# A transformer layer in eight row tiles: the norm, the stores and the loads issued per 128-row part instead of per tile

## The chip, the cores and the metric

The kernel runs on the 8 cores of one Trainium2 chip. Each core holds one prompt of 4096 rows and 16 of the 128 single-row samples; the cores share nothing but the weights that they read. The metric is the device time in microseconds (us) of the slowest core. All times of the trace below are of that core (core 4), counted from the start of its span.

## The reference, cut to what matters

```python
def decoder_layer(x, ...):
    x = x + 0.5 * rms_norm(swiglu(rms_norm(x, g1pre), w_ffn1_in, w_ffn1_out), g1post)   # FFN1
    xn = rms_norm(x, gmpre)
    q_swa, k_swa, v_swa, q_mem, x_rnn, g_rnn = split(xn @ w_in)
    o = concat[window attention (8 heads, window 128, sinks) | attention to 256 memory rows
               | conv(4) and a gated linear recurrence]                                  # mixer
    x = x + rms_norm(o @ w_out, gmpost)
    x = x + 0.5 * rms_norm(swiglu(rms_norm(x, g2pre), w_ffn2_in, w_ffn2_out), g2post)   # FFN2
```

x is 4096 x 1024 a prompt, the inner width of an FFN is 2816. Everything comes in as float32; the matrix work is done in bf16.

## The kernel before

A prompt goes through the layer in 8 tiles of 512 rows (`n_ptiles`, `NT`); a tile is four parts ("subs", s = 0 to 3) of 128 rows, which lie in `x_res[:, s, :]`. A tile passes FFN1, the mixer and FFN2, one after the other; the 16 samples follow behind the last tile in the same way.

Each of the three stages begins with a **prenorm** (`prenorm_transpose`, L492 to L509) of the four subs. For one sub that is: ACT squares and sums the row (`junk<-x_res`), DVE and POOL make the factor of it (`small`), ACT scales (`xn<-x_res,small`), TensorE transposes in 8 matmuls (`psb<-ident,xn`), and 8 small DVE operations write the result into `xnT`. The stage's first matrix product reads all four subs of `xnT`.

Each stage ends with an **out loop** over the four subs: a group of matmuls (44 in an FFN, 16 in the mixer, 128x512 each) into a pair of PSUM banks, and `postnorm_residual` (L511): ACT squares the result (`junk<-ps`), DVE multiplies (`tmp<-ps,gpost`), DVE and POOL make the factor, and DVE adds to `x_res[:, s, :]`. Three pairs of banks go round.

The order is the program's. `Prog.add` puts each instruction at the end of its engine's list, and works out from the names it reads and writes which others it must wait for; each engine goes through its own list from the first to the last row and never takes a later row first. The transfers stand in the list of SP, so a transfer that waits holds up all behind it.

Weights: in tile 0 they come as float32 through two buffers (`stage`, 2 MB a load), ACT, DVE and POOL cast them in turn (`cast_op`), and SP stores the bf16 form to a scratch tensor; from tile 1 on (`switch_to_cached`) they are read from there. A piece of the first FFN matrix, a "slab" of 1 MB in bf16, has a place in a ring: 2 places in tile 0, 6 from then on. `wbig` holds by turns an FFN's second matrix and the two of the mixer (`load_mix_weights`). Small constants are loaded by SP at the start, each with a semaphore of its own.

A tile begins with one load of all its 2 MB of x (L964, `x_res<-x_prompt`) and ends with one store of them (L970, `y_prompt<-x_res`). Behind that store and that load stand, in the list of SP, the first slabs of the next FFN1.

Of the kernel before, what the change touches and what calls it, by code (L numbers as in the profile page):

```python
# [7 lines left out]
AF = mybir.ActivationFunctionType  # L8
ALU = mybir.AluOpType
# [187 lines left out]
def build(n_ptiles=8, do_sample=True, stop_after=None):  # L197
# [191 lines left out]
    def cst_key():  # L389
        cst_i[0] += 1  # L390
        return "cst%d" % cst_i[0]
# [11 lines left out]
                                            compare_op=ALU.is_ge, fill=0.0, base=0, channel_multiplier=1),  # L403
          reads=["ones_f", ("stage", 1)], writes=["mask_prev"])
    for i in range(4):
        dma_in_nc(gpre[:, i, :], ln_pre[i].rearrange("(k p) -> p k", p=128), [("gpre", i)], cst_key())
    for i in range(3):
        dma_in(gpost[i][:], ln_post[i].partition_broadcast(128), [("gpost", i)], cst_key())
    for c in range(2):
        dma_in_nc(convw[:, c, :], conv_w[:, c * 128:(c + 1) * 128].rearrange("j p -> p j"), [("convw", c)], cst_key())  # L410
    for i, src in enumerate([conv_b, rg_ba, rg_bx, rg_lambda]):
        dma_in_nc(rgc[:, i, :], src.rearrange("(c p) -> p c", p=128), [("rgc", i)], cst_key())
# [5 lines left out]
    dma_in(sink_raw[:], swa_sinks.rearrange("(a h) -> a h", a=1), ["sink_raw"], cst_key())  # L418
# [16 lines left out]
    for gi, wsrc in enumerate([rg_wa, rg_wx]):  # L435
        for c in range(2):
            for l in range(2):
                dma_in(stv[l * 64:(l + 1) * 64, gi, c, l * 64:(l + 1) * 64], wsrc[2 * c + l], [("stage", 0)], "stage_wbd%d%d%d" % (gi, c, l))
    copy("pool", wbd[:], stv, [("stage", 0)], ["wbd"])
    stage_ring.i = 1  # L440

# [46 lines left out]
    def rstd_from_ss(ss_ap, ss_name, c1, c2, pn):  # L488
        v, vn = small_next("v")
        r, rn = small_next("r")  # L490
        ts("dve", v[0:pn], ss_ap[0:pn], c1, c2, ALU.mult, ALU.add, [ss_name], [vn])
        tt("pool", r[0:pn], v[0:pn], neg_half[0:pn], ALU.pow, [vn, "neg_half"], [rn])  # L492
        return r, rn

    def prenorm_transpose(src_sub, src_names, nsub, pn, gi, dstT, dst_name_fn):
        for s in range(nsub):
            ss, ssn = small_next("ss")
            act(junk[0:pn], src_sub(s), AF.Square, [src_names[s]], [ssn, "junk"], accum=ss[0:pn])
            r, rn = rstd_from_ss(ss, ssn, 1.0 / D, EPS, pn)
            xn, xnn = xn_ring.next()  # L500
            act(xn[0:pn], src_sub(s), AF.Copy, [src_names[s], rn], [xnn], scale=r[0:pn])
            k = psb_next()
            for kc in range(8):
                P.add("pe", (lambda k, kc, xn: lambda h: h.transpose(out=psb[:, k, kc * 128:kc * 128 + pn], in_=xn[0:pn, kc * 128:(kc + 1) * 128],  # L504
                                                                   identity=ident[0:pn, 0:pn]))(k, kc, xn),
                      reads=[xnn, "ident"], writes=[("psb", k)])
# [17 lines left out]
    def ffn(fi, gi_pre, gi_post, n, nsub, pn):  # L524
        prenorm_transpose(lambda s: x_res[0:pn, s, :], [("x", s) for s in range(nsub)], nsub, pn, gi_pre, xnT,
                          lambda s: ("xnT", s))
        xnT_names = [("xnT", s) for s in range(nsub)]
        win = w_ffn_in[fi]
        wout = w_ffn_out[fi]
        for j in range(6):  # L530
            c0 = j * 512
            w = min(512, DFF - c0)
            nch = w // 128
            for part in range(2):
                wsl, wsn = wsr[0].next()
                src = win[:, part * DFF + c0: part * DFF + c0 + w].rearrange("(k p) f -> p k f", p=128)
                piece("f%ds%dp%d" % (fi, j, part), src, 8, w, wsl[:, :, 0:w], [wsn] + wslab_claim(wsn))
# [16 lines left out]
        for s in range(nsub):  # L554
# [61 lines left out]
    def mixer_prompt(ti, last):  # L616
        n = NT
        prenorm_transpose(lambda s: x_res[:, s, :], [("x", s) for s in range(4)], 4, 128, 1, xnT, lambda s: ("xnT", s))
# [124 lines left out]
        for s in range(4):  # L743
# [197 lines left out]
    def switch_to_cached():  # L941
# [96 lines left out]
```

How the kernel before makes its waits and increments, by code:

```python
    def emit_engine(self, e, handle, sems, dma_sems):  # L137
        for ins in self.lists[e]:
            w_eng, w_dma = ins.waits
            for se, d in w_eng.items():
                handle.wait_ge(sems[se], d.tok_val)
            for k, v in w_dma.items():
                handle.wait_ge(dma_sems[k], v)
            r = ins.fn(handle)
            if ins.is_dma:
                r.then_inc(dma_sems[ins.dma_key], 16)
            elif ins.needs_inc:
                r.then_inc(sems[e], 1)
        if e == "sp":
            done = set()
            for ins in self.final_dma:
                if ins.dma_key in done:
                    continue
                done.add(ins.dma_key)
                handle.wait_ge(dma_sems[ins.dma_key], self.dma_count[ins.dma_key] * 16)
```

## Time and profile before

| what | value |
|---|---|
| time, median of 3 runs (lowest to highest) | 4562.91 us (4554.8 to 4739.45) |
| time of the profiled execution | 4562.99 us |
| its span on the slowest core | 4561.4 us |
| spans of the eight cores | 4518.1 to 4561.4 us |
| TensorE busy (matmuls) | 2648.9 us, 58% of the span |
| DVE, ACT, POOL busy | 1422.0, 944.1, 216.1 us (31, 21, 5%) |
| mean granted TensorE clock | 0.750 of 2.4 GHz |
| DMA | 497.51 MB, 109 GB/s on average |
| chain that ended last, by engine | PE 50%, DVE 19%, DMA 11%, issue 7%, ACT 7% |

A busy share is a mean over stages that differ. To see what a stage is worth, one looks at the stretch between two stages: when TensorE's last matmul of the one ends, when its first of the next begins, and which instructions stand between them in the chain of waits.

### The profile page before, as it was taken

What the parts mean: (1) busy time and instruction counts of PE and PEld (TensorE: products, weight loads), DVE (VectorE), ACT (ScalarE), POOL (GpSimd) and SP (SyncE); (2) the same over time, 40 slices, a digit from 0 to 9 for tenths busy, and PEclk for the clock granted to TensorE, in tenths of its full rate; (3) what the DMA queues carried; (4) which work ended last, traced back from release to release, by engine and by line L of the source; (5) the groups of instructions that cost most, each with busy time, mean ns of one, the idle gap of its engine ahead of it and who ended that gap; (6) DMA issues with size and microseconds to landing.
All of it is one profiled execution on the core that took longest, in us unless ns stands there. A gap on an engine that the chain in (4) does not pass through costs nothing.

```text
span 4561.4 us, 39224 instructions; the slowest of 8 cores (4518.1 to 4561.4 us)
## 1 busy us (share of the span) xinstructions
PE 2648.9 (58%) x12996; PEld 1213.8 (27%) x13204; DVE 1422.0 (31%) x2594; ACT 944.1 (21%) x1443; POOL 216.1 (5%) x437
## 2 busy tenths in 40 slices
PE   2634465844785395727594477539573759448332
PEld 1211122411332142313241133214231324113221
DVE  1125321253123522262225412352226222442131
ACT  2212321123112311122112311221112211231101
POOL 1000000000000000000000000000000000000130
PEclk8766677966987597858796698759785879669555
DMA  5943294320343024402232033302340223122738
GB/s 155 285 144 117 78 294 148 117 77 28 121 138 106 0 97 146 150 0 97 98 112 87 21 120 145 106 0 97 143 153 0 97 93 113 36 74 107 248 58 153
DMA packets 229174, 497.51 MB, mean 109 GB/s; under 512 B 41602, under 2 KB 150946, under 8 KB 194386
## 3 DMA queue, kind: packets, MB, share of 16 engines
q1 hardware_dynamic: 228978, 495.00, 34.1%
q8 instruction: 110, 1.80, 0.2%
q14 instruction: 86, 0.70, 0.1%
HBM read 437.04 MB, written 60.04 MB: 109 GB/s over the span
## 4 chain that ended last, share of the span: by engine, by line
PE 50%; DVE 19%; DMA 11%; issue 7%; ACT 7%; POOL 2%; SPq 2%; DVEq 1%; ACTq 0%; POOLq 0%
PE ps L354 48%; DVE rd L385 8%; DVE xnT L371 5%; ACT xn L364 2%; DVE gT L367 2%; PE psb L504 2%; DMA stage<-w_ffn_in 2%; DMA stage<-w_ffn_out 2%; DMA x_res<-x_prompt 2%; POOL small L367 2%; DMA y_prompt<-x_res 1%; ACT L364 1%; DVE tmp L367 1%; DMA xr<-state_conv 1%; SPq L471 1%
## 5 line engine op out<-in xcount | busy, mean ns | idle before, releaser
L354 PE MATMUL ps<-wbig,gT 128*128 128x512 bf16 (+1 forms) x3376 | 780.5, 391 | 181.3 <-DVE gT L367 88.6
L364 ACT ACTIVATE gT<-ps 128x512 bf16<-128x512 f32 (+2 forms) x706 | 372.0, 537 | 1734.4 <-PE ps L354 1729.9
L354 PE MATMUL ps<-xnT,stage 128*128 128x512 bf16 (+1 forms) x3528 | 692.9, 353 | 32.4 <-DMA stage<-scr_f0s4p 5.2
L354 PE MATMUL ps<-xnT,wslab 128*128 128x512 bf16 (+2 forms) x2696 | 611.2, 386 | 140.3 <-DVE xnT L371 63.4
L367 DVE TENSOR_TENSOR gT<-ps,gT 128x512 bf16<-128x512 f32 (+1 forms) x396 | 251.2, 634 | 1129.6 <-PE ps L354 1126.5
L504 PE MATMUL psb<-ident,xn 128*128 128x128 bf16 (+1 forms) x808 | 100.2, 302 | 776.9 <-ACT xn L364 776.9
L354 PEld LDWEIGHTS ps<-wbig,gT 128*128 128x128 bf16 (+1 forms) x3432 | 339.4, 99 | 622.2 <-issue 240.9
L354 PEld LDWEIGHTS ps<-xnT,stage 128*128 128x128 bf16 x3584 | 320.3, 99 | 400.6 <-issue 30.5
L385 DVE RECIPROCAL rd<-ps 64x256 f32<-64x256 f32 (+2 forms) x256 | 348.5, 1361 | 163.7 <-PE ps L354 147.3
L354 PEld LDWEIGHTS ps<-xnT,wslab 128*128 128x128 bf16 x2768 | 266.4, 104 | 479.3 <-issue 229.0
L371 DVE TENSOR_SCALAR xnT<-psb,gpre 128x128 bf16<-128x128 bf16 (+1 forms) x808 | 228.1, 282 | 408.3 <-PE psb L504 330.8
L367 DVE TENSOR_TENSOR tmp<-ps,gpost 128x1024 f32<-128x1024 f32 (+1 forms) x99 | 121.2, 1224 | 563.5 <-ACT junk L364 561.1
L504 PEld LDWEIGHTS psb<-ident,xn 128*128 128x128 bf16 (+1 forms) x808 | 76.7, 136 | 806.6 <-issue 806.6
L364 ACT ACTIVATE junk<-ps 128x1024 bf16<-128x1024 f32 (+1 forms) x99 | 101.3, 1023 | 784.8 <-PE ps L354 784.8
L367 POOL TENSOR_TENSOR small<-small,neg_half 128x1 f32<-128x1 f32 (+1 forms) x200 | 109.5, 547 | 2914.6 <-DVE small L373 2914.6
L354 PE MATMUL ps<-xnT,wbig 128*128 128x512 bf16 (+1 forms) x848 | 186.0, 381 | 66.7 <-DVE wbig L379 27.3
L354 PE MATMUL ps<-gT,vaug 128*128 128x256 bf16 (+1 forms) x316 | 93.0, 349 | 192.5 <-DVE gT L367 147.6
L364 ACT ACTIVATE xn<-x_res,small 128x1024 bf16<-128x1024 f32 (+1 forms) x99 | 113.6, 1147 | 363.9 <-POOL small L367 363.9
L354 PE MATMUL ps<-gT 64*128 64x256 bf16 (+1 forms) x380 | 59.3, 309 | 203.6 <-DVE gT L367 147.6
L376 DVE SCALAR_TENSOR_TENSOR x_res<-tmp,small,x_res 128x1024 f32<-128x1024 f32 (+1 forms) x99 | 127.1, 1284 | 79.7 <-POOL small L367 79.7
L364 ACT ACT_TABLE_LOAD x83 | 106.5, 1283 | 187.8 <-PE ps L354 168.4
L364 ACT ACTIVATE junk<-x_res 128x1024 bf16<-128x1024 f32 (+1 forms) x99 | 103.4, 1044 | 182.7 <-DMA x_res<-x_prompt 159.2
(101 smaller groups left out, 1083.4 us busy)
## 6 DMA issues: line engine op xcount, KB each, us to landing
stage<-w_ffn_in SPq DMA_DIRECT2D x20, 2048.0 KB, 16.1
wbig<-scr_f0o SPq DMA_DIRECT2D x40, 1024.0 KB, 12.1
wbig<-scr_f1o SPq DMA_DIRECT2D x40, 1024.0 KB, 11.5
wbig<-scr_wmi SPq DMA_DIRECT2D x24, 1024.0 KB, 9.7
stage<-w_ffn_out SPq DMA_DIRECT2D x10, 2048.0 KB, 15.2
x_res<-x_prompt SPq DMA_DIRECT2D x8, 2048.0 KB, 9.9
y_prompt<-x_res SPq DMA_DIRECT2D x8, 2048.0 KB, 7.9
wslab<-scr_f0s0p SPq DMA_DIRECT2D x16, 1024.0 KB, 13.2
```

Of the source, the lines that this page charges most:

```text
L354: P.add("pe", lambda h: h.matmul(out, lhsT=lhsT, rhs=rhs, start=start, stop=stop), reads=reads, writes=writes)
L364: P.add("act", lambda h: h.activation(out=out, in_=in_, func=func, **kw), reads=reads, writes=writes)
L367: P.add(eng, lambda h: h.tensor_tensor(out=out, in0=in0, in1=in1, op=op), reads=reads, writes=writes)
L371: P.add(eng, lambda h: h.tensor_scalar(out=out, in0=in0, scalar1=s1, scalar2=None, op0=op0), reads=reads, writes=writes)
L376: P.add("dve", lambda h: h.scalar_tensor_tensor(out=out, in0=in0, scalar=scalar, in1=in1, op0=op0, op1=op1), reads=reads, writes=writes)
L385: P.add("dve", lambda h: h.reciprocal(out=out, in_=in_), reads=reads, writes=writes)
L471: P.add("sp", lambda h: h.dma_start(out=dst_ap, in_=scratch[pid]), reads=[("scr", pid)], writes=dst_names, dma_key=("ld",) + tuple(dst_nam ...
L504: P.add("pe", (lambda k, kc, xn: lambda h: h.transpose(out=psb[:, k, kc * 128:kc * 128 + pn], in_=xn[0:pn, kc * 128:(kc + 1) * 128], ident ...
```

## The change

`prenorm_transpose` is cut into a function for one sub, `prenorm_sub`. The out loops of the prompt's stages run through `out_loop`, which calls for each sub the group, then `postnorm_residual`, then, for the sub before it, `after_sub`; that is the prenorm of the next stage, and at the end of a tile also the store of the sub to `y_prompt` and the load of the next tile's sub into the same place. The first five slabs of the next FFN1 (and of FFN2, two in tile 0) are asked for earlier in the list of SP. The small constants are loaded from ACT's list, with one semaphore, each behind the one before.

```diff
+    def dma_cst(dst, src, names, nonc=False):
+        ...
+            P.add("act", lambda h: h.dma_start(out=dst, in_=src), writes=list(names) + ["cst_chain"], dma_key="cst")
...
     for i in range(4):
-        dma_in_nc(gpre[:, i, :], ln_pre[i].rearrange("(k p) -> p k", p=128), [("gpre", i)], cst_key())
+        dma_cst(gpre[:, i, :], ln_pre[i].rearrange("(k p) -> p k", p=128), [("gpre", i)], nonc=True)
...
-                dma_in(stv[l * 64:(l + 1) * 64, gi, c, l * 64:(l + 1) * 64], wsrc[2 * c + l], [("stage", 0)], "stage_wbd%d%d%d" % (gi, c, l))
+                dma_cst(stv[l * 64:(l + 1) * 64, gi, c, l * 64:(l + 1) * 64], wsrc[2 * c + l], [("stage", 0)])
...
+    def out_loop(nsub, pn, group, gi_post, half_factor, after_sub):
+        for s in range(nsub):
+            pk = group(s)
+            postnorm_residual(pk, s, pn, gi_post, half_factor)
+            if after_sub is not None and s >= 1:
+                after_sub(s - 1)
+        if after_sub is not None:
+            after_sub(nsub - 1)
...
+    def prefetch_slabs(fi, count):
+        order = [(j, part) for j in range(6) for part in range(2)]
+        for (j, part) in order[:count]:
+            prefetched[(fi, j, part)] = load_slab(fi, j, part)
...
+        if before_out is not None:
+            before_out()
+
+        def group(s):
             pk = pair()
...
-            postnorm_residual(pk, s, pn, gi_post, True)
+            return pk
+        out_loop(nsub, pn, group, gi_post, True, after_sub)
...
         load_mix_weights()
+        if at_start is not None:
+            at_start()
...
-            postnorm_residual(pk, s, 128, 1, False)
+            return pk
+        out_loop(4, 128, group, 1, False, after_sub)
...
+    def pre_sub(gi):
+        return lambda s: prenorm_sub(s, x_res[:, s, :], ("x", s), 128, gi, xnT, ("xnT", s))
+
     for ti in range(n_ptiles):
-        if ti == 1:
-            switch_to_cached()
         t0 = ti * NT
-        dma_in(x_res[:], x_prompt[t0:t0 + NT, :].rearrange("(s p) d -> p s d", p=128), [("x", s) for s in range(4)], "xld")
-        ffn(0, 0, 0, NT, 4, 128)
...
-        dma_out(y_prompt[t0:t0 + NT, :].rearrange("(s p) d -> p s d", p=128), x_res[:], [("x", s) for s in range(4)], "yst")
+        last = ti == n_ptiles - 1
+        npf = 2 if ti == 0 else 5
+        if ti == 0:
+            for s in range(4):
+                dma_in(x_res[:, s, :], x_prompt[t0 + s * 128:t0 + (s + 1) * 128, :], [("x", s)], ("xld", s))
+            for s in range(4):
+                pre_sub(0)(s)
+        ffn(0, 0, 0, NT, 4, 128, do_pre=False, after_sub=pre_sub(1))
+        mixer_prompt(ti, last, do_pre=False, after_sub=pre_sub(2), at_start=lambda: prefetch_slabs(1, npf))
+
+        def after2(s, t0=t0, last=last):
+            dma_out(y_prompt[t0 + s * 128:t0 + (s + 1) * 128, :], x_res[:, s, :], [("x", s)], ("yst", s))
+            if not last:
+                dma_in(x_res[:, s, :], x_prompt[t0 + NT + s * 128:t0 + NT + (s + 1) * 128, :], [("x", s)], ("xld", s))
+                pre_sub(0)(s)
+        def before2(ti=ti):
+            if ti == 0:
+                switch_to_cached()
+            prefetch_slabs(0, 5)
+        ffn(1, 2, 2, NT, 4, 128, do_pre=False, after_sub=after2, before_out=before2 if (not last or do_sample) else None)
```

ACT's list from the out loop of FFN1 in tile 1 to the first product of the mixer, before (`junk,small<-ps` is the square of a group's result, `sem_pe` the wait for the group's last matmul):

```order
L364 ACTIVATE junk,small<-ps 128x1024 [waits sem_pe,sem_act] x4
L364 ACTIVATE junk,small<-x_res 128x1024 [waits sem_dve,sem_act]
L364 ACTIVATE xn<-x_res,small 128x1024 [waits sem_pool]
L364 ACTIVATE junk,small<-x_res 128x1024 [waits sem_dve,sem_act]
L364 ACTIVATE xn<-x_res,small 128x1024 [waits sem_pool]
```

and with the change:

```order
L370 ACTIVATE junk,small<-ps 128x1024 [waits sem_pe,sem_act] x2
L370 ACTIVATE junk,small<-x_res 128x1024 [waits sem_dve,sem_act]
L370 ACTIVATE xn<-x_res,small 128x1024 [waits sem_pool]
L370 ACTIVATE junk,small<-ps 128x1024 [waits sem_pe,sem_act]
L370 ACTIVATE junk,small<-x_res 128x1024 [waits sem_dve,sem_act]
L370 ACTIVATE xn<-x_res,small 128x1024 [waits sem_pool]
L370 ACTIVATE junk,small<-ps 128x1024 [waits sem_pe,sem_act]
L370 ACTIVATE junk,small<-x_res 128x1024 [waits sem_dve,sem_act]
L370 ACTIVATE xn<-x_res,small 128x1024 [waits sem_pool]
L370 ACTIVATE junk,small<-x_res 128x1024 [waits sem_dve,sem_act]
L370 ACTIVATE xn<-x_res,small 128x1024 [waits sem_pool]
```

The prenorm of sub 0 moved from behind the fourth square to behind the second, that of sub 1 to behind the third, that of sub 2 to behind the fourth.

TensorE's list at the same place, before:

```order
L354 MATMUL ps<-wbig,gT 128x512 x176
L504 MATMUL psb<-ident,xn 128x128 x32
L354 MATMUL ps<-xnT,wbig 128x512 x96
L354 MATMUL ps<-wbig,xnT 128x128 x32
L354 MATMUL ps<-gT 128x256 x4
```

and with the change:

```order
L360 MATMUL ps<-wbig,gT 128x512 x88
L509 MATMUL psb<-ident,xn 128x128 x8
L360 MATMUL ps<-wbig,gT 128x512 x44
L509 MATMUL psb<-ident,xn 128x128 x8
L360 MATMUL ps<-wbig,gT 128x512 x44
L509 MATMUL psb<-ident,xn 128x128 x16
L360 MATMUL ps<-xnT,wbig 128x512 x96
```

The first 8 transposes moved to between the second and the third group of 44, the next 8 to between the third and the fourth.

SP's list at the end of tile 1, before (`scr_f0s` are slabs of the next FFN1):

```order
L471 DMA wbig<-scr_f1o 128x2048
L351 DMA y_prompt<-x_res 128x4x1024 [waits sem_dve]
L342 DMA x_res<-x_prompt 128x4x1024 [waits dsem_35]
L471 DMA wslab<-scr_f0s0p 128x4096 [waits sem_pe,dsem_36]
L471 DMA wslab<-scr_f0s0p 128x4096 [waits sem_pe,dsem_37]
```

and with the change:

```order
L477 DMA wbig<-scr_f1o 128x2048
L477 DMA wslab<-scr_f0s0p 128x4096 [waits sem_pe,dsem_17]
L477 DMA wslab<-scr_f0s0p 128x4096 [waits sem_pe,dsem_18]
L477 DMA stage<-scr_f0s1p 128x4096 [waits sem_pe,dsem_19]
L477 DMA stage<-scr_f0s1p 128x4096 [waits sem_pe,dsem_20]
L477 DMA stage<-scr_f0s2p 128x4096 [waits sem_pe,dsem_21]
L357 DMA y_prompt<-x_res 128x1024 [waits sem_dve]
L342 DMA x_res<-x_prompt 128x1024 [waits dsem_22]
L357 DMA y_prompt<-x_res 128x1024 [waits sem_dve]
L342 DMA x_res<-x_prompt 128x1024 [waits dsem_23]
```

Five slabs moved ahead of the store and the load of x, and these come in four pairs, each load behind its own store.

## Rows read from the trace of the kernel before

**Rows 1.** Windows: us, busy PE PEld DVE ACT POOL (instructions), clock, DMA share, GB/s

```profile
1394.80:1426.00 31.20, 4.06 (x34) 3.23 (x34) 11.90 (x39) 9.97 (x14) 2.74 (x5) 0.58 0.89 260
```

**Rows 2.** Timeline, FFN1 to mixer: start, us, engine, operation, count [idle before, releaser]

```profile
1394.96 1.02 ACT L364 ACTIVATE junk<-ps 128x1024 bf16<-128x1024 f32 x1 [8.38 <-PE ps L354]
1398.26 1.28 DVE L376 SCALAR_TENSOR_TENSOR x_res<-tmp,small,x_res 128x1024 f32<-128x1024 f32 x1 [0.80 <-POOL small L367]
1400.40 1.15 ACT L364 ACTIVATE xn<-x_res,small 128x1024 bf16<-128x1024 f32 x1 [3.08 <-POOL small L367]
1401.69 1.01 PE L504 MATMUL psb<-ident,xn 128*128 128x128 bf16 x8 [6.88 <-ACT xn L364]
1419.47 1.15 ACT L364 ACTIVATE xn<-x_res,small 128x1024 bf16<-128x1024 f32 x1 [4.26 <-POOL small L367]
1426.00 14.17 PE L354 MATMUL ps<-xnT,wbig 128*128 128x512 bf16 x54 [4.12 <-DVE xnT L371]
```

**Rows 3.** Windows, the clock after a pause and at a stage's start

```profile
1278.30:1282.00 3.70, 3.68 (x9) 1.32 (x9) 0.00 (x0) 0.34 (x1) 0.00 (x0) 0.50 0.02 4
1282.00:1286.00 4.00, 4.00 (x16) 1.66 (x15) 0.00 (x0) 0.86 (x2) 0.00 (x0) 0.81 0.00 0
1399.00:1401.60 2.60, 0.00 (x0) 0.00 (x0) 0.61 (x2) 1.20 (x2) 0.55 (x1) 0.62 1.01 240
```

**Rows 4.** Chain of waits, the mixer's out loop to FFN2: start, us, what

```profile
1560.44 8.55 PE ps L354 x32
...
1606.72 12.97 PE ps L354 x49
```

**Rows 5.** Chain of waits, FFN2 to the next tile's FFN1

```profile
1232.77 7.37 DMA y_prompt<-x_res
1240.19 10.30 DMA x_res<-x_prompt
1250.58 1.16 ACT junk L364 x2
...
1278.32 13.32 PE ps L354 x49
...
1291.70 10.74 PE ps L354 x49
```

**Rows 6.** DMA issues in the first 35 us: count, size, median us to landing

```profile
tmp<-mem_prompt SPq DMA_DIRECT2D x2, 512.0 KB, 4.5
...
stage<-rg_wa SPq DMA_DIRECT2D x4, 16.0 KB, 2.0
...
gpre<-ln_ffn_pre SPq DMA_DIRECT2D x2, 4.0 KB, 3.9
convw<-conv_w SPq DMA_DIRECT2D x2, 2.0 KB, 8.8
```

**Rows 7.** Timeline of the start: the memory's prenorm and the first x

```profile
34.66 1.06 ACT L364 ACTIVATE junk<-tmp 128x1024 bf16<-128x1024 f32 x1 [15.04 <-DMA tmp<-mem_prompt]
...
57.07 0.45 SPq L342 DMA_DIRECT2D x_res<-x_prompt  x1
...
66.74 1.06 ACT L364 ACTIVATE junk<-x_res 128x1024 bf16<-128x1024 f32 x1 [9.00 <-DMA x_res<-x_prompt]
```

**Rows 8.** Tile 0: ACT's first mixer work, FFN2's second slab, its fifth (timelines)

```profile
361.30 3.22 ACT L364 ACTIVATE gT<-ps 128x512 bf16<-128x512 f32 x6
...
371.17 3.75 SPq L479 DMA_DIRECT2D stage<-w_ffn_in  x1
...
534.62 9.25 PE ps L354 x31
...
561.30 0.38 SPq L479 DMA_DIRECT2D stage<-w_ffn_in  x1
```

**Rows 9.** Page: DMA issues of the whole span; chain of waits: the last tile's store

```profile
stage<-w_ffn_in SPq DMA_DIRECT2D x20, 2048.0 KB, 16.1
...
4205.53 7.92 DMA y_prompt<-x_res
```

More of the change, by code:

```diff
@@ L345, in dma_in_nc @@
         P.add("sp", lambda h: h.dma_start(out=dst, in_=src, allow_slow_non_contiguous=True), writes=names, dma_key=key)
+    def dma_cst(dst, src, names, nonc=False):
+        if nonc:
+            P.add("act", lambda h: h.dma_start(out=dst, in_=src, allow_slow_non_contiguous=True), writes=list(names) + ["cst_chain"], dma_key="cst")
+        else:
+            P.add("act", lambda h: h.dma_start(out=dst, in_=src), writes=list(names) + ["cst_chain"], dma_key="cst")
     def dma_out(dst, src, names, key, nonc=False):
@@ L417, in build @@
     memset("pool", sink_full[:], 0.0, ["sink_full"])
-    dma_in(sink_raw[:], swa_sinks.rearrange("(a h) -> a h", a=1), ["sink_raw"], cst_key())
+    dma_cst(sink_raw[:], swa_sinks.rearrange("(a h) -> a h", a=1), ["sink_raw"])
     act(sink_exp[:], sink_raw[:], AF.Exp, ["sink_raw"], ["sink_exp"])
@@ L493, in rstd_from_ss, with prenorm_sub @@
         return r, rn
+    def prenorm_sub(s, src, src_name, pn, gi, dstT, dst_name):
+        ss, ssn = small_next("ss")
+        act(junk[0:pn], src, AF.Square, [src_name], [ssn, "junk"], accum=ss[0:pn])
+        r, rn = rstd_from_ss(ss, ssn, 1.0 / D, EPS, pn)
+        xn, xnn = xn_ring.next()
+        act(xn[0:pn], src, AF.Copy, [src_name, rn], [xnn], scale=r[0:pn])
+        k = psb_next()
+        for kc in range(8):
+            P.add("pe", (lambda k, kc, xn: lambda h: h.transpose(out=psb[:, k, kc * 128:kc * 128 + pn], in_=xn[0:pn, kc * 128:(kc + 1) * 128],
+                                                               identity=ident[0:pn, 0:pn]))(k, kc, xn),
+                  reads=[xnn, "ident"], writes=[("psb", k)])
+        for kc in range(8):
+            ts("dve", dstT[:, kc, s * 128:s * 128 + pn], psb[:, k, kc * 128:kc * 128 + pn], gpre[:, gi, kc:kc + 1], None, ALU.mult, None,
+               [("psb", k), ("gpre", gi)], [dst_name])
@@ L495, in prenorm_transpose @@
     def prenorm_transpose(src_sub, src_names, nsub, pn, gi, dstT, dst_name_fn):
         for s in range(nsub):
[L497 to L506, printed above, removed]
@@ L507, in prenorm_transpose @@
-            for kc in range(8):
-                ts("dve", dstT[:, kc, s * 128:s * 128 + pn], psb[:, k, kc * 128:kc * 128 + pn], gpre[:, gi, kc:kc + 1], None, ALU.mult, None,
-                   [("psb", k), ("gpre", gi)], [dst_name_fn(s)])
+            prenorm_sub(s, src_sub(s), src_names[s], pn, gi, dstT, dst_name_fn(s))
+    def out_loop(nsub, pn, group, gi_post, half_factor, after_sub):
[6 more added lines that the diff above has]
+            after_sub(nsub - 1)
@@ L522, in postnorm_residual, with slab_src, load_slab, ffn @@
         stt(x_res[0:pn, s, :], tmp[0:pn], r[0:pn], x_res[0:pn, s, :], ALU.mult, ALU.add, [tmpn, rn, ("x", s)], [("x", s)])
-    def ffn(fi, gi_pre, gi_post, n, nsub, pn):
-        prenorm_transpose(lambda s: x_res[0:pn, s, :], [("x", s) for s in range(nsub)], nsub, pn, gi_pre, xnT,
-                          lambda s: ("xnT", s))
+    prefetched = {}
+    def slab_src(fi, j, part):
+        c0 = j * 512
+        w = min(512, DFF - c0)
+        return w_ffn_in[fi][:, part * DFF + c0: part * DFF + c0 + w].rearrange("(k p) f -> p k f", p=128), w
+    def load_slab(fi, j, part):
+        src, w = slab_src(fi, j, part)
+        wsl, wsn = wsr[0].next()
+        piece("f%ds%dp%d" % (fi, j, part), src, 8, w, wsl[:, :, 0:w], [wsn] + wslab_claim(wsn))
+        return wsl, wsn
+    def prefetch_slabs(fi, count):
+        order = [(j, part) for j in range(6) for part in range(2)]
+        for (j, part) in order[:count]:
+            prefetched[(fi, j, part)] = load_slab(fi, j, part)
+    def ffn(fi, gi_pre, gi_post, n, nsub, pn, do_pre=True, after_sub=None, before_out=None):
+        if do_pre:
+            prenorm_transpose(lambda s: x_res[0:pn, s, :], [("x", s) for s in range(nsub)], nsub, pn, gi_pre, xnT,
+                              lambda s: ("xnT", s))
         xnT_names = [("xnT", s) for s in range(nsub)]
-        win = w_ffn_in[fi]
         wout = w_ffn_out[fi]
         for j in range(6):
-            c0 = j * 512
-            w = min(512, DFF - c0)
+            w = min(512, DFF - j * 512)
             nch = w // 128
             for part in range(2):
-                wsl, wsn = wsr[0].next()
-                src = win[:, part * DFF + c0: part * DFF + c0 + w].rearrange("(k p) f -> p k f", p=128)
-                piece("f%ds%dp%d" % (fi, j, part), src, 8, w, wsl[:, :, 0:w], [wsn] + wslab_claim(wsn))
+                if (fi, j, part) in prefetched:
+                    wsl, wsn = prefetched.pop((fi, j, part))
+                else:
+                    wsl, wsn = load_slab(fi, j, part)
                 for fl in range(nch):
@@ L553, in ffn @@
             piece("f%do%d" % (fi, pc), src, nf, D, wv[:, f0:f0 + nf, :], [("wbig", f0 + i) for i in range(nf)])
-        for s in range(nsub):
+        if before_out is not None:
+            before_out()
+        def group(s):
             pk = pair()
@@ L614, in mem_kv_prompt, with mixer_prompt @@
             act(mkT[:, cm, :], ps[:, b, 0:256], AF.Copy, [PSN(b)], ["mkT"])
-    def mixer_prompt(ti, last):
+    def mixer_prompt(ti, last, do_pre=True, after_sub=None, at_start=None):
         n = NT
-        prenorm_transpose(lambda s: x_res[:, s, :], [("x", s) for s in range(4)], 4, 128, 1, xnT, lambda s: ("xnT", s))
+        if do_pre:
+            prenorm_transpose(lambda s: x_res[:, s, :], [("x", s) for s in range(4)], 4, 128, 1, xnT, lambda s: ("xnT", s))
         xnT_names = [("xnT", s) for s in range(4)]
         load_mix_weights()
+        if at_start is not None:
+            at_start()
         def proj(col0, evac):
@@ L742, in mixer_prompt, with group @@
         om_names = [OMN(i) for i in range(8)]
-        for s in range(4):
+        def group(s):
             pk = pair()
```

14 lines of the change are left out of this document (4 added, 10 removed).

## The prediction

> **What bounds the kernel now.** I read the page first. TensorE is busy 58% of the span, and the other engines less, so what counts is when TensorE stands still. The windows by stage of one middle tile (1278 to 1774 us) show where: the two FFNs run without a break, and the time goes between the stages. The chain of waits and the timeline then show what stands there.
>
> From FFN1's last matmul to the mixer's first there are 31.2 us, in which TensorE has 4 us of work [rows 1]. The timeline shows a ladder [rows 2]: the last group ends about 0.15 us before ACT's square at 1394.96, so at 1394.8; the factor and the addition end 4.7 us later (1398.26 + 1.28); `xn` of sub 0 starts at 1400.40; the transposes come after 6.88 us without work and take 1.01. `xn` of sub 3 starts at 1419.47, so each further sub costs (1419.47 - 1400.40) / 3 = 6.4 us: scaling, transposes, eight DVE operations and the next factor follow one another. From the mixer's out loop to FFN2 the chain has 1606.72 - 1560.44 = 46.3 us, of which the first two groups are 8.55 [rows 4]. From FFN2 to the next FFN1 the same ladder waits first for the store of x (7.37) and its load (10.30) [rows 5]; TensorE's last matmul ended 4.8 us before the store, at 1228.0, so it is 50.3 us.
>
> The clock matters too. After about 5 us without matmuls the granted clock falls, to a mean of 0.62 in 1399 to 1401.6, and a stage starts at 0.50, with 9 matmuls in 3.7 us, then 16 in 4 us [rows 3]. The first 49 matmuls of a stage take 12.97 or 13.32 us where 49 later take 10.74 [rows 4, 5]: a restart costs 2.2 to 2.6 us, I take 2.4. A later 128x512 matmul is 10.74 / 49 = 0.219 us.
>
> **FFN1 to mixer.** The order of ACT's list decides this. The prenorm of sub 0 stands behind the square of group 1's result, which waits for group 1's last matmul, and its transposes stand on TensorE between groups 1 and 2. So TensorE ends group 1, then waits through square, addition, factor and `xn`: the rungs that [rows 2] shows behind the last group, 6.88 + 1.01 = 7.9 us. DVE agrees: the factor of sub 0 stands behind the addition of sub 1. Group 2 cannot start, as its matmuls stand behind the transposes. The same comes after group 2. Behind group 3 come sub 2 and sub 3, two rungs fewer than the four of today: 31.2 - 2 x 6.4 = 18.4. Together 7.9 + 7.9 + 18.4 = 34.2 against 31.2, so 3.0 more. And groups 2 and 3 start at half clock, two restarts of 2.4: 4.8. **7.8 more a tile, 8 tiles: +62.**
>
> The mixer's weights (five loads, issued as today when FFN1's last matmul ends) are now needed 12.8 us sooner. I cost that at nothing, since their stretch moves 260 GB/s [rows 1] and the 3.7 MB that the first product wants need about 14 us of the 18.4; a slower transfer would show here.
>
> **Mixer to FFN2.** Groups 0 and 1 take 8.55 as today. Then pause 7.9, group 2 (16 matmuls from half clock: 9 in 3.7 us and 7 at the 4.0 / 16 of the next window, 5.4), pause 7.9, group 3 5.4, then 18.4: 53.6 against 46.3. **7.3 more a tile: +58.** Here the four groups were already ahead of DVE, so nothing of what is overlapped had been on the path.
>
> **FFN2 to the next FFN1**, seven times. Store and load of one sub are 512 KB each. The trace has no such store; its bounds are the 2.0 of a 16 KB transfer [rows 6] and the 7.37 of four times the size [rows 5]. A quarter of the difference above 2.0 gives 3.3. A load of 512 KB takes 4.5 [rows 6]. Pair: 7.8, between 4.0 and 17.7. Sub 0 is final 4.7 after group 0, that is 9.6 - 4.7 = 4.9 us before group 1 ends (44 x 0.219 = 9.6), so it is back 2.9 us after that end, and DVE is free for its factor only at 4.7: hidden, the pause stays 7.9. After group 2 there is more slack. Sub 3 is on the path: 4.7 + 7.8, then what lies today from the landing to the first matmul without three rungs, (1278.32 - 1250.5) - 19.1 = 8.7, gives 21.2. Sum 7.9 + 7.9 + 21.2 + 4.8 for two restarts = 41.8 against 50.3. **8.5 less, seven times: -60.** The slabs asked for earlier bring nothing here: today they land under the four rungs. With the pair at 4.0 the end is bounded by sub 2's DVE work (18.4), 2.8 less a tile; the other bound is a rival below.
>
> A rule of the Trainium skill speaks against this split: "DMA: Bandwidth & Descriptors", section "Measured (HBM→SBUF, 128 partitions, SWDGE, issued from GpSimd)", asks for at least 1 MiB a transfer. The trace agrees in so far as four loads of 4.5 in a row would be 18.0 where one of 2 MB took 10.3. The fit that the page gives, for another way of issuing, makes a 512 KB transfer 3.2 us (an estimate), the pair 6.4 and the whole sum 10 us lower.
>
> **The start.** Today the constants are issued without waiting, and ACT squares the memory's first row at 34.66 [rows 7]. Now 22 transfers stand in ACT's list, each waiting for the one before, and that square stands behind them all. Eight small ones land after 2.0, the four `gpre` after 3.9 [rows 6]; three `gpost` of 512 KB I take at 4.5, the sinks at 2.0, and the six strided ones, smaller than `gpre`, at 2.0 to 3.9, middle 2.7. 16 + 15.6 + 13.5 + 2 + 16.2 = 63, with 3 for the first issue and ACT's own work 66: 31 later. The first x then needs 4.5 instead of 66.74 - 57.07 = 9.7. **+26**, between +7 (all at 2.0) and +63 (the six at the 8.8 that they took behind others). SP, now free of the constants, gains nothing, as its next work waits for the memory's result.
>
> **Tile 0.** Two slabs of FFN2 are now cast in front of the mixer's work. The second is asked for at 371.17, lands 16.1 later by the page's median, at 387.3, and its cast stands on ACT ahead of the work that today starts at 361.30 [rows 8, 9]: 26 later. FFN2, whose weights arrive slower than it uses them, gets a start: its fifth slab's load goes out behind the casts of slabs that are there already, some 19 us after FFN2 begins (two slabs of 32 matmuls, 9.3 and 7.0, and a cast of 2 to 3) instead of 561.30 - 534.62 = 26.7: 7 less. **+19**, between 0 and +26.
>
> **The samples** no longer wait for the last store, 7.9 [rows 9], and five slabs (5.2 MB, 20 us at the 260 GB/s of [rows 1]) are there already; today's FFN1 of the samples waits for its loads. Between 8 and 28, middle **-18**.
>
> **Sum.** 62 + 58 - 60 + 26 + 19 - 18 = +87 on the profiled execution's 4563 (span 4561.4, and the median of the runs is the same): **4650 us, 1.9% more.** A measurement of this kernel tells about 2% from no change, that is 4654.
>
> **The rivals.** *The overlap works as written on the label*: no pause, each prenorm under the next group. Per tile 18.4 for 31.2, 8.55 + 7.0 + 18.4 for 46.3, 21.2 for 50.3, with +27 for the rest: 4563 - 102 - 99 - 204 + 27 = 4185. Against it stands the order of ACT's list.
>
> *The pauses cost no clock.* Then 4.8 x 8 + 3.8 x 8 + 4.8 x 7 = 102 are not lost: 4548. For it: a pause is one rung, not four. Against it: the fall after 5 us in [rows 3], inside a pause of 6.88.
>
> *The transfers of x meet the prefetch.* At the end of a tile five slabs of 1 MB are asked for just ahead of the first store. If a pair takes the 17.7 of the large ones, sub 0 is back 12.8 after group 1's end; from there to the end of the transposes is 8.7 less the 4.1 of [rows 2] = 4.6, a pause of 17.4 instead of 7.9; sub 3's end becomes 31.1 instead of 21.2. 19.4 more, seven times: 4786. From a pair of about 8.4 on the result is over 2%. For it: the load of x today shares the queues too and takes 10.30. Against it: the slabs wait for places freed while FFN2's first half runs, a group and more before the first store.
>
> *The start and tile 0 are free*, since other work covers them: 4605.
>
> **How the numbers follow.** My sum 0.54, with a range of its own of 4605 to 4695, a little more of it below 4654 than above (0.29 and 0.25); overlap works 0.06; no clock lost 0.10; transfers meet 0.17; start free 0.13. Faster by over 2%: 0.06. Within 2%: 0.29 + 0.10 + 0.13 = 0.52. Slower: 0.25 + 0.17 = 0.42. For 8 in 10 the range runs from 4565 to 4735; outside lie the overlap, half of the clock case and the upper half of the transfers.
>
> **What would show it.** In the profile after: TensorE idle about 6.9 us before the transposes that follow groups 1 and 2, released by ACT's `xn`; the next group of 44 taking some 12 us; about 18 us from group 3 to the mixer, 21 to the next FFN1; ACT's first square near 66 us. I am wrong if the groups run on without a pause, if the clock stays at 1.0 through it, or if ACT is released by x_prompt's load after groups 1 and 2.

## The result and the profile after

The changed kernel takes **4636.72 us** (median of ten runs), the kernel before in the same comparison 4569.64 us: **1.0149 times as long, 95% interval 1.0129 to 1.0169**. The prediction was 4650 us. Where a time below has no interval, it is that of the executions in which the granted clock was the same on all eight cores (of e10, which had none, that of the slowest core of the half whose clock was as in those), since in some executions one half of the chip runs at a lower clock, of the kernel before as of the changed one. The profiled execution has a span of 4634.2 us, 72.8 more than before.

The first row of the page of the changed kernel:

```profile
span 4634.2 us, 39328 instructions; the slowest of 8 cores (4612.1 to 4634.2 us)
```

**The pause.** The timeline from FFN1 to the mixer in the middle tile answers [rows 2] (columns as there):

```profile
1441.87 1.02 ACT L370 ACTIVATE junk<-ps 128x1024 bf16<-128x1024 f32 x1 [8.38 <-PE ps L360]
...
1448.67 1.01 PE L509 MATMUL psb<-ident,xn 128*128 128x128 bf16 x8 [6.95 <-ACT xn L370]
...
1460.52 1.02 ACT L370 ACTIVATE junk<-ps 128x1024 bf16<-128x1024 f32 x1 [11.99 <-PE ps L360]
...
1467.31 1.01 PE L509 MATMUL psb<-ident,xn 128*128 128x128 bf16 x8 [6.95 <-ACT xn L370]
...
1468.55 11.37 PE L360 MATMUL ps<-wbig,gT 128*128 128x512 bf16 x43 [0.22 <-issue]
...
1498.49 1.91 PE L360 MATMUL ps<-xnT,wbig 128*128 128x512 bf16 x4 [4.08 <-DVE xnT L377]
```

Before, the transposes stood behind the last group; now they stand behind groups 1 and 2, and TensorE waits 6.95 us for each (6.88 in [rows 2]). ACT squares the group's result first and gets to `xn` some 5.5 us later. After group 3 the mixer starts 1498.49 - 1479.9 = 18.6 us later (forecast 18.4); it is released by `xnT`, so the mixer's weights are not late, as the prediction took it.

**The tile's end.** The chain of waits from FFN2 to the next FFN1 answers [rows 5]:

```profile
1783.79 1.12 ACT junk L370 x2
...
1790.52 1.01 PE psb L509 x8
...
1792.61 9.37 PE ps L360 x41
...
1808.84 1.01 PE psb L509 x8
...
1810.07 11.29 PE ps L360 x43
...
1826.16 2.62 DMA y_prompt<-x_res
1828.84 3.53 DMA x_res<-x_prompt
...
1840.83 12.55 PE ps L360 x49
```

The same two pauses; only the last sub's store and load are on the path, 6.15 us for both where the kernel before waits 17.7.

**The clock.** Windows of that stretch (columns as in [rows 1]; the granted clock is the third figure from the end, 1.00 for 2.4 GHz and 0.50 for 1.2):

```profile
1786.00:1788.00 2.00, 0.00 (x0) 0.00 (x0) 1.20 (x3) 0.98 (x2) 0.55 (x1) 0.62 0.00 0
1791.50:1793.00 1.50, 1.28 (x4) 0.45 (x3) 1.03 (x4) 0.00 (x0) 0.00 (x0) 0.50 0.48 156
1793.00:1795.00 2.00, 2.00 (x10) 0.94 (x9) 1.24 (x5) 0.00 (x0) 0.00 (x0) 0.93 0.37 145
1804.00:1806.00 2.00, 0.00 (x0) 0.00 (x0) 1.20 (x3) 0.53 (x2) 0.55 (x1) 1.00 0.00 0
1806.00:1808.00 2.00, 0.00 (x0) 0.00 (x0) 0.77 (x2) 0.45 (x1) 0.55 (x1) 0.74 0.21 84
1812.00:1814.00 2.00, 2.00 (x6) 0.70 (x5) 0.78 (x3) 0.00 (x0) 0.00 (x0) 0.56 0.07 29
```

TensorE stands still from 1783.7 and from 1802.0. In the first pause the clock is at 0.62 between 2 and 4 us in, and back at 0.93 when the next group has worked for some 2 us. In the second it is still at 1.00 there, falls to 0.74 later, and is still at 0.56 between 2 and 4 us into the group. So both groups behind a pause start at half clock. The fall "after about 5 us" that the prediction read in [rows 3] is that of one pause; in the first pause here the clock has fallen before 4 us.

**The start and tile 0.** Chain of waits over the first 70 us, then ACT's first square (timeline; 34.66 in [rows 7]):

```profile
1.07 6.52 DMA gpre<-ln_ffn_pre
7.67 7.91 DMA gpre<-ln_mix_pre
15.64 2.70 DMA gpre<-ln_ffn_pre
...
50.04 2.01 DMA stage<-rg_wa
```

```profile
64.79 1.06 ACT L370 ACTIVATE junk<-tmp 128x1024 bf16<-128x1024 f32 x1 [14.62 <-DMA stage<-rg_wx]
```

The 22 transfers follow one another, as forecast. At the end of tile 0 the chain shows what it shows in no other tile: the first store and the first load are late, behind a slab of the prefetch:

```profile
767.72 9.82 DMA stage<-scr_f0s1p
778.49 8.64 DMA y_prompt<-x_res
787.19 4.62 DMA x_res<-x_prompt
```

### The profile page after: what moved, and what is told of

Read it like the earlier page. It is cut to its first block, busy times and chain, and to the rows that moved or that the text cites. A ratio compares the mean times of both kernels' runs of the same rounds, so it can differ in the third digit from the quotient of the medians.

```text
span 4634.2 us, 39328 instructions; the slowest of 8 cores (4612.1 to 4634.2 us)
## 1 busy us (share of the span) xinstructions
PE 2712.6 (59%) x12996; PEld 1231.0 (27%) x13204; DVE 1422.4 (31%) x2594; ACT 950.6 (21%) x1443; POOL 217.1 (5%) x437
## 4 chain that ended last, share of the span: by engine, by line
PE 51%; DVE 17%; DMA 11%; issue 8%; ACT 7%; POOL 2%; SPq 2%; DVEq 1%; ACTq 0%; POOLq 0%
PE ps L360 49%; DVE rd L391 7%; DMA stage<-w_ffn_in 3%; ACT xn L370 2%; DVE gT L373 2%; DVE xnT L377 2%; PE psb L509 2%; POOL small L373 2%; DVE tmp L373 2%; DMA stage<-w_ffn_out 2%; ACT junk L370 1%; ACT L370 1%; SPq L477 1%; DMA x_res<-x_prompt 1%; DVE rgbuf L382 1%
## 5 line engine op out<-in xcount | busy, mean ns | idle before, releaser
L360 PE MATMUL ps<-wbig,gT 128*128 128x512 bf16 (+1 forms) x3376 | 861.6, 418 | 188.3 <-DVE gT L373 88.6
L360 PE MATMUL ps<-xnT,wslab 128*128 128x512 bf16 (+2 forms) x2696 | 601.1, 382 | 156.7 <-DVE xnT L377 63.0
L360 PEld LDWEIGHTS ps<-wbig,gT 128*128 128x128 bf16 (+1 forms) x3432 | 361.2, 106 | 675.3 <-issue 352.5
L360 PE MATMUL ps<-xnT,wbig 128*128 128x512 bf16 (+1 forms) x848 | 184.9, 380 | 100.7 <-ACT gT L370 33.1
L360 PEld LDWEIGHTS ps<-xnT,wbig 128*128 128x128 bf16 x864 | 81.8, 104 | 202.0 <-issue 124.3
## 6 DMA issues: line engine op xcount, KB each, us to landing
stage<-w_ffn_in SPq DMA_DIRECT2D x20, 2048.0 KB, 16.1
wbig<-scr_f0o SPq DMA_DIRECT2D x40, 1024.0 KB, 11.7
stage<-w_ffn_out SPq DMA_DIRECT2D x10, 2048.0 KB, 15.6
```

Of the source, the lines that this page charges most:

```text
L360: P.add("pe", lambda h: h.matmul(out, lhsT=lhsT, rhs=rhs, start=start, stop=stop), reads=reads, writes=writes)
```

## The experiments

The theory: (a) the pauses come from the order of the engines' lists, ACT's above all, (b) each also costs clock, (c) the start pays for the chain of constants, (d) tile 0 for its two slabs, and (e) the split of the transfers gains at the tile's end. The rivals are those of the prediction.

**e4: the order of ACT's list.** Square, factor and scaling of sub s-1 come ahead of the postnorm of sub s:

```diff
 for s in range(nsub):
     pk = group(s)
-    postnorm_residual(pk, s, ...)
-    if s >= 1: after_sub(s - 1)
+    if s >= 1: f = prenorm_front(x_res[:, s - 1, :], ...)   # square, factor, xn
+    postnorm_residual(pk, s, ...)
+    if s >= 1: prenorm_back(s - 1, f, ...)                  # transposes, xnT
```

> The changed kernel with the prenorm cut in two: squares, factor and scaling of part s-1 stand ahead of the postnorm of part s in the lists of ACT, DVE and POOL, so they need not wait for group s; transposes and the eight DVE operations stay behind it. Theory (list order alone makes the pauses): in the FFNs the transposes follow the group without a pause; FFN1 to mixer has one tail of about 15 us and no restart: 22 less a tile than changed; mixer to FFN2, where ACT and DVE need over 8 us a part and a group 3.5, 9 less; FFN2 to the next FFN1, where part s-1 comes back from memory only 1.5 us after group s ends, 4 to 5 less. 174 + 71 + 32 = 277 less: 4360. Rival (something else holds TensorE there, banks or the transfers): the pauses of 6.9 us stay or only change their releaser, and the time stays above 4560.

Measured: 4401.71 us, **0.9634 of the kernel before (0.9612 to 0.9656)**. Its chain of waits from FFN1 to the mixer has no pause, and a new wait (the second fence is the timeline at its end):

```profile
1385.60 9.50 PE ps L360 x44
1395.09 0.54 PE psb L512 x8
1395.63 9.51 PE ps L360 x44
...
1408.68 12.35 DMA wbig<-scr_wmi
1421.27 18.94 PE ps L360 x79
```

```profile
1416.24 3.02 DVE L377 TENSOR_SCALAR xnT<-psb,gpre 128x128 bf16<-128x128 bf16 x8 [3.31 <-PE psb L512]
...
1421.27 22.61 PE L360 MATMUL ps<-xnT,wbig 128*128 128x512 bf16 x96 [5.14 <-DMA wbig<-scr_wmi]
```

In the middle tile, from the first product of one stage to that of the next, FFN1 to the mixer takes 132.8 us (-21.6 against the changed kernel's 154.4, -22 expected), the mixer to FFN2 181.8 (-6.3, -9 expected), FFN2 to the next FFN1 150.5 (-3.7, -4.5 expected). (a) holds: the same work in another order, and the pause is gone where nothing else is late. The run moves rows in the lists of ACT, DVE and POOL together, so it does not single out ACT's. In all 4360 was expected: each stretch gave a little less than that, tile 0 gave 24 us instead of 35, and the samples lost 3.4. In the mixer the group takes 3.5 us and the norms of a sub on ACT and DVE 9.4, so that there they set the pace. What is late next in FFN1 is the mixer's weights: they can only be loaded when the last group no longer reads `wbig`. The mixer starts 16.1 us after that group's end; the last sub's `xnT` is written 2.0 us before that (1416.24 + 3.02), so the wait for the weights is worth 2.0 of the 16.1.

**e5: the clock alone.** The pauses stay; 28 products without use keep TensorE at work in them:

```diff
 pk = group(s)
+if 1 <= s < nsub - 1:
+    for i in range(28):     # into the bank that the next group overwrites
+        mm(ps[:, nb, :], ident[:, 0:pn], sink_full[:, 0:512], True, True, ...)
 postnorm_residual(pk, s, ...)
```

> The changed kernel, with 28 more products of 128x512 on TensorE behind groups 1 and 2 of every out loop (their result is overwritten at once by the next group), so that TensorE works through most of each pause of 6.9 us. Everything else is as in the changed kernel, the pauses included. Theory (each pause also costs a restart from a lower clock): the transposes still come 6.9 us after the group's end, but the group behind them runs at full clock: the 44 matmuls behind a pause in the FFNs take 9.6 instead of 10.4 (group 2) and 11.3 to 11.7 (group 3), the 16 of the mixer 3.5 instead of 5.1 to 5.6. That is about 3.2 a tile in FFN1, 4 in the mixer and 2.7 in seven tiles' FFN2: 8 x 3.2 + 8 x 4 + 7 x 2.7 = 77, so about 4560. Rival (the time behind a pause is not the clock's but the refilling of TensorE's queue and the loads of weights, or the filling delays the transposes): 4630 or more.

Measured: **0.995 of the kernel before (0.9909 to 0.9992)**, and 4517.7 to 4525.1 us, some 115 less than the changed kernel. The kernel before, timed beside each of the two, was itself some 14 us faster here, which leaves about 100. Timeline of TensorE (core 1) and a window in the pause:

```profile
1406.58 6.21 PE L360 MATMUL ps<-sink_full,ident 128*128 128x512 bf16 x28
1413.69 0.61 PE L509 MATMUL psb<-ident,xn 128*128 128x128 bf16 x8 [0.90 <-ACT xn L370]
1414.13 9.66 PE L360 MATMUL ps<-wbig,gT 128*128 128x512 bf16 x44
```

```profile
1408.00:1410.00 2.00, 2.00 (x11) 0.88 (x9) 1.28 (x2) 1.16 (x3) 0.46 (x1) 1.00 0.00 0
```

The transposes come as late as before (6.9 us after the group), but at 1.00: transposes and group take 10.1 us instead of 11.7 and 12.6 in FFN1 and of 11.5 and 12.5 in FFN2, and 4.1 instead of 6.4 and 6.6 in the mixer. That is 12.6 a tile of the 13.1 by which tiles 1 to 6 are shorter (482.9 against 496.1). (b) holds, and its rival falls. More work made the kernel faster: the expected 77 left out that the transposes run at half clock too (6 x 0.4 a tile, about 18). Of the rest, 13.0 lie in the samples, in whose out loops nothing was filled, so they are not the clock's.

**e1, e7: the constants.** In e1 `dma_cst` issues on SP again, as before the change. In e7 it stays on ACT without the chain:

```diff
-P.add("act", ..., writes=list(names) + ["cst_chain"], dma_key="cst")
+P.add("act", ..., writes=names, dma_key=cst_key())
```

> The changed kernel with one part undone: the 22 constants are loaded from SP's list again, each with its own semaphore, as before the change. Theory (the chain of 22 transfers in ACT's list delays the first FFN by its whole length): the memory's first square goes back from 64.8 to about 35 us, the first FFN from 119.9 to about 90 to 94, and 26 us of the 4637 are gone: 4611. Rival (the start is hidden under the arrival of tile 0's weights, which come later than they are used): the first FFN starts earlier, but the second tile's start moves by less than 10 us: over 4627.

> The changed kernel, with the 22 constants still in ACT's list ahead of its first square, but without the wait of each for the one before. Theory (the chain costs the start, 28 us, and not the place in ACT's list): as with the constants on SP, 4618 with 5 to either side, and the first square near 35 to 40 us instead of 64.8. Rival (it is ACT's list, in which the square of the memory stands behind 22 issues whatever they wait for): about 4634, first square at 55 us or later.

Measured: e1 4618.4 us, 1.0113 of the kernel before (1.0084 to 1.0142), 7 above what was expected; e7 4621.97 us in one execution (no ratio). The interval of e1 overlaps that of the changed kernel, so it is the timeline that shows the gain: tile 0's FFN1 starts at 91.85 instead of 119.87, and its FFN2 27.8 sooner, so the gain is not hidden. The first square in e1 and in e7 (timelines of ACT):

```profile
36.81 1.06 ACT L370 ACTIVATE junk<-tmp 128x1024 bf16<-128x1024 f32 x1 [17.02 <-DMA tmp<-mem_prompt]
```

```profile
42.73 1.06 ACT L371 ACTIVATE junk<-tmp 128x1024 bf16<-128x1024 f32 x1 [13.98 <-DMA stage<-rg_wx]
```

So of the 28 us between 36.81 and 64.79 the chain has 22 and the place in ACT's list 6; 2 more lie between e1 and the kernel before (34.66). (c) holds for the larger part. Of the 28 gained at the start 17.3 are left at the end of e1's profiled span; 7 of the difference are lost over tiles 1 to 6, about 1 a tile. That was not followed further: the cores of one execution differ by 22 us, and each profile is of its slowest.

**e2: tile 0 without the two slabs.**

```diff
-npf = 2 if ti == 0 else 5
+npf = 0 if ti == 0 else 5
```

> The changed kernel without the two slabs of FFN2 that tile 0 loads and casts ahead of the mixer's work; all else as changed. Theory (the casts stand on ACT and POOL ahead of the mixer's evacuations and wait for transfers that land late, and FFN2 gives little of it back): tile 0 from the start of FFN1 to the start of FFN2 gets 26 to 30 us shorter, FFN2 of tile 0 2 to 8 us longer, in all 20 to 28 less: 4609 to 4617. Rival (the head start pays for itself in FFN2): within 8 us of 4637.

Measured: 4622.14 us, 1.0121 of the kernel before (1.0102 to 1.0141). The first product of tile 0's FFN2, in the changed kernel and in e2 (timelines of TensorE; FFN1 starts at 119.87 and 119.23):

```profile
604.18 16.08 PE L360 MATMUL ps<-xnT,wslab 128*128 128x512 bf16 x62 [3.66 <-DVE xnT L377]
```

```profile
570.40 9.43 PE L360 MATMUL ps<-xnT,wslab 128*128 128x512 bf16 x32 [3.28 <-DVE xnT L377]
```

FFN1 to FFN2 of tile 0 is 33.1 shorter, FFN2 to the next tile 6.9 longer. The slabs cost 33 and give 7 back: (d) holds by these rows. The totals alone would not tell, as the intervals of e2 and of the changed kernel overlap: of the 26 gained in tile 0, 16.3 are left at the end of the profiled span, and 4609 to 4617 was expected.

**e3, e8, e9, e10: the transfers.** In e3 the four prenorms stand behind the out loop, as before the change; e8 adds e1 and e2; e9 is e8 without the prefetch; e10 is e8 with one store and one load for the whole tile:

```diff
 for s in range(nsub):                        # e3
     pk = group(s)
     postnorm_residual(pk, s, ...)
-    if s >= 1: after_sub(s - 1)
+    dma_fn(s)                                # store and load of sub s
+for s in range(nsub): pre_fn(s)              # prenorms
...
-    prefetch_slabs(0, 5)                     # e9, and npf = 0 in every tile
```

> The changed kernel with one part undone: the prenorms of the four parts stand behind the out loop again, as before the change, while the stores and loads of x stay per part inside the loop and the slabs stay prefetched. Theory (each prenorm inside the loop stops TensorE for a rung of 7.9 us and restarts its clock, and only the split of the transfers gains): FFN1 to mixer 6.7 us less a tile, mixer to FFN2 7.4 less, FFN2 to the next FFN1 6.6 less, since there the four rungs now begin right behind the last group, 31 us instead of 57 less two groups: 54 + 59 + 46 = 159 less, 4478, below the kernel before. Rival (the loss lies in the start, tile 0 and the traffic of the prefetch, not in the order): within 30 us of 4637, and the gap between FFN2 and FFN1 stays near 50 us because the transfers of x still end last.

> The transfer part of the change alone: stores and loads of x part by part and the prefetch, with the prenorms behind the out loop as in the kernel before, the constants on SP as before, and no slabs ahead in tile 0. Theory (these two cost 28 and 26 at the start and are given back in part): 4466 - 28 - 26 = 4412, with some 10 lost later tile by tile; that is 3.4% under the kernel before, all of it from the boundaries (7 x 20) and the samples (16). Rival (the transfers at the boundary gain only together with what the start loses, since weights then come later): 4450 or more.

> The transfer part of the change without its prefetch: stores and loads of x part by part, prenorms behind the out loop, constants as before, and every slab loaded where its FFN uses it. Theory (what the boundary gains comes from the split of the transfers, and the slabs asked for earlier bring nothing there, as the prediction put it): the boundary stays at 147 us as in the kernel with split and prefetch, and only the samples lose what the prefetch gave them, 16: 4401 + 16 = 4417 with 10 to either side. Rival (the gain at the boundary needs the slabs, since without the long wait for x they come too late): the first slab lands 10 or more after the last transposes, 7 x 10 = 70 more, 4480 or above.

> The prefetch of the change alone: slabs asked for ahead of the mixer's work and of FFN2's out loop (none in tile 0's mixer), prenorms behind the out loop, constants as before, and one store and one load of 2 MB behind the last group, as before the change. Theory (the prefetch brings nothing at the boundaries, only the samples' 16): 4562 - 16 = 4546 with 12 to either side, boundary 166 us. Rival (the prefetch carries part of the boundaries' 20 a tile): 4500 or less.

Measured: e3 4468.33 us in one execution (no ratio). e8 4402.87 us, **0.9668 of the kernel before (0.9653 to 0.9683)**. e9 4423.67 and 4426.1 us (no ratio). e10 4531 to 4542 us, in line with 4546 (no ratio). The tile's end in the chains of e8 and of e10 (core 2):

```profile
1678.63 1.12 ACT junk L370 x2
...
1685.35 1.03 PE psb L509 x8
...
1704.59 1.03 PE psb L509 x8
1708.99 6.07 PE ps L360 x17
```

```profile
1794.06 6.57 DMA y_prompt<-x_res
1800.70 9.61 DMA x_res<-x_prompt
...
1837.73 62.35 PE ps L360 x282
```

In e8 no transfer is on the path: sub 0 has been back for long, and the three others come back while the rungs run. From FFN2 to FFN1 it takes 147.0 us; 147.0 in e9, without prefetch; 162.1 to 164.0 in tiles 2 to 6 of e10 (core 2), with prefetch and whole transfers; 163.0 to 166.4 before, from core to core (means of tiles 1 to 6). (e) holds, and the gain is the split's: e9 has all of it without the prefetch, e10 with the prefetch none that stands out of the spread of the cores. e9's span is 23.7 longer than e8's: 9.2 of it are there when tile 2 begins, the rest comes with the samples. As totals the two cannot be compared, since the kernel before was slower beside e9 too (4572.79 to 4587.16) than beside e8 (4549.56 to 4561.38). What did not come as expected: e3 to e8 saves 65.7, where e1 and e2 alone saved 17.3 and 16.3 in their profiles. By stretches, 27.1 of the 65.7 lie at the start and 28.5 in tile 0, as priced, and 9.9 in the samples.

**e6: all together.** Constants on SP, no slabs in tile 0, e4's order in FFN1, the mixer's prenorms behind its loop, and at the tile's end a lag of two subs, so that a load has one more group to come back:

```diff
-ffn(0, ..., after_sub=pre_sub(1))
-mixer_prompt(..., after_sub=pre_sub(2), ...)
-ffn(1, ..., after_sub=after2, ...)
+ffn(0, ..., after_sub=(None, 1, 1))              # lag 1
+mixer_prompt(..., after_sub=(None, 2, 4), ...)   # behind the loop
+ffn(1, ..., after_sub=(after2, 0, 2), ...)       # lag 2
```

> All that the runs before pointed to in one kernel: the constants on SP's queue, no slabs ahead in tile 0, square, factor and scaling of the prenorm one sub ahead of the postnorm in FFN1's out loop (lag 1), the prenorms of the mixer behind its whole out loop, and a lag of two subs at the tile's boundary, so that the load of x has a group more. Theory (the gains stand in different stretches and add): from the 4399 of the kernel with the prenorm ahead, -28 for the constants and -26 for tile 0 as measured one by one; FFN2 starts 12.0 sooner in each of 8 tiles (from the last mixer group the end without pauses is 182.4 - 188.1 from the mixer's start in the one, 181.8 in the other, so about nothing there, if the mixer's ladder of four rungs stays): about 0 to -40; at the boundary, -4 to -11 a tile. Sum about 4250 to 4330. Rival (what starts sooner waits later for weights, as tile by tile some of the gain of the single runs was lost): 4370 or more.

Measured: 4230.0 and 4230.7 us, **0.929 of the kernel before (0.927 to 0.931)**, 20 below the expected range. The middle tile takes 450.3 us (e4: 465.2): FFN1 to the mixer 132.4, the mixer to FFN2 180.2, FFN2 to the next FFN1 137.8. Its chain, FFN1 to the mixer and FFN2 to the next FFN1:

```profile
1312.87 0.54 PE psb L512 x8
1313.41 9.51 PE ps L360 x44
...
1326.54 11.78 DMA wbig<-scr_wmi
1338.56 11.64 PE ps L360 x44
```

```profile
1626.14 9.51 PE ps L360 x44
1635.79 1.12 ACT junk L370 x2
...
1645.64 1.03 PE psb L512 x8
...
1656.48 23.71 PE ps L360 x101
```

With the lag of two the tile's end has no pause, and 20.8 us from the last group to the next FFN1 instead of two pauses and a tail: 12.7 less than in e4, where 4 to 11 were expected. The gains add. In FFN1 15.6 us a tile are left from the last group to the mixer. The mixer's weights land last there, but the last sub's `xnT` is written only 1.5 us before the mixer starts, so a second place for the weights, which was not tried, could give about 1.5 and not 15.6; the rest is that sub's own norm and transposes.

## Why the prediction came out as it did

By stretches, from the first matmul of each stage in TensorE's timeline, of the two profiled executions (tiles 1 to 7 as means; tile 0 with all that it holds):

| term | forecast | measured |
|---|---|---|
| start | +26 | +25.7 |
| tile 0, its pauses and its tile's end included | +25.6 | +39.0 |
| FFN1 to mixer, tiles 1 to 7 | 7 x 7.8 = +54.6 | 7 x 6.0 = +42 |
| mixer to FFN2, tiles 1 to 7 | 7 x 7.3 = +51.1 | 6 x 6.5 + 7.1 = +46 |
| FFN2 to next FFN1, tiles 1 to 6 | 6 x -8.5 = -51 | 6 x -11.5 = -69 |
| samples | -18 | -10.9 |
| sum | +88 | +73 |

The measured column goes by the slowest core of each execution. Over all eight cores the mean span grew by 86.8 us, from 4540.2 to 4627.0. Before, core 4 stood 21 us above the mean, 13 of it from FFN2 to the next FFN1: its store and load of x have medians of 7.9 and 9.9 us, where cores 0, 2 and 7 have 6.6 and 7.8 or 7.9. In the changed kernel the slowest core stands 7 above the mean. On the mean core that stretch shrank by 9.2 a tile and not by 11.5, so a part of the 73 depends on which core was slowest.


- *The pauses.* Right in place, cause and length: 6.95 us behind groups 1 and 2, released by `xn` (forecast 6.88), and 18.6 behind group 3 (18.4). e4 shows that the order of the lists is the cause. "Overlap works" falls for this kernel; what it promised needs the order of e4 or e6.
- *The restarts.* Taken as 2.4 from a stage's start. Against 44 x 0.219 = 9.6, the group behind a pause loses 1.1 and 2.0 in FFN1, 0.8 and 1.9 in FFN2: after a pause of one rung the low clock lasts for less of the next group than at a stage's start, and shortest behind the first pause. This is the mis-sized term of both FFN stretches. With the transposes, which the forecast had inside its 7.9, the clock is worth 12.6 a tile (e5), and the rival "the pauses cost no clock" had priced it at 102 in all: e5 took back 100 to 115. The price was right, the rival was not.
- *Store and load.* 7.8 for the pair was an estimate; the seven on the path took 6.15 to 7.78, mean 6.8. The fit in the Trainium skill ("DMA: Bandwidth & Descriptors", "Anatomy of one DMA — SWDGE (gpsimd) path") gave an estimate of 6.4, nearer, though for another way of issuing. The rule of the Trainium skill on the same page, "Measured (HBM→SBUF, 128 partitions, SWDGE, issued from GpSimd)", to batch transfers to at least 1 MiB, is about the rate, and there the trace agrees: four stores of 2.6 are 10.5 where e10's whole one takes 6.57. The split wins all the same, by 15 to 17 us a tile (e8 against e10), since at most one of the four pairs is on the path.
- *Transfers meet the prefetch.* The rival holds in tile 0 alone: the first store took 8.64 and its load 4.62, behind a slab. There the tile's FFN2 gave back 4.9 where 15.5 were forecast, although the 7 of the early slabs came (e2: 6.9). From tile 1 on the load ends early enough, and e9 shows that the slabs neither help nor harm.
- *Tile 0's slabs.* 26 forecast from the second slab's landing; 33.1 by e2. The pauses in tile 0 cost 10.7 (e2 against before) instead of 15.1; with the point before, the row of tile 0 is 13 too low.
- *Start.* Right to 0.3 in the sum, by errors that cancel: the two first `gpre` took 6.5 and 7.9 (3.9 forecast), the strided ones after them 2.0 to 2.2 (2.7). "Start and tile 0 free" falls with e1 and e2.
- *Samples.* Counted from tile 7's FFN2, the last group of their FFN1 ended 17.2 sooner. 6.3 were lost behind it in waits for weights: the mixer's took 14.41 us, 11.75 before, and FFN2's last slab 27.66, 22.67 before.

Errors of both signs, about -36 in tiles 1 to 7 and +20 in tile 0 and the samples, bring the 88 down to 73, so that the sum came this near is partly luck. The forecast of no gain rested on the order of the lists, and that held.

## What to carry to other kernels

When a stage's work for part s-1 is issued in the loop of part s, put the rungs that the next matmuls wait for ahead of the evacuation of part s in every in-order list; behind it, each part costs a full rung, and the matrix engine's clock on top. Give a part that must first travel to memory and back one more group of lag. A transfer cut into parts is worth its lower rate when all but the last part lie under other work, and a chain through one semaphore is paid at the start of the program, where nothing covers it.

## What had not been expected of the hardware

- A pause of 6.95 us on TensorE costs 0.8 to 2.0 us of clock in the 44 matmuls behind it, and up to 2.5 with the transposes: it goes with when in the pause the granted clock falls (0.62 at 2 to 4 us into one pause, still 1.00 at that point in the next). 28 useless matmuls kept it at 1.00, and the kernel became about 2% faster than without them.
- In a chain of small loads the first two took 6.5 and 7.9 us, the third of the same kind 2.7.
- One store of 512 KB took 2.6 us and one of 2 MB 6.57; loads of the same sizes 3.5 to 4.5 and 9.61. From core to core the medians of the 2 MB transfers differ (store 6.6 to 7.9, load 7.8 to 9.9 on the cores compared).
